# Two-unit quarter products for block 4, a split gate load, and a reordered tail in a one-core hybrid layer

**Profiler page.** The page is one execution under the profiler, slowest core; times in us unless marked ns, Lnnn a source line. Parts: engine busy times, 40 slices in busy tenths (PEclk is TensorE's granted clock), DMA queues, the critical chain, the costliest instruction groups (busy, mean ns, idle before and its releaser), DMA issues.

```text
span 1547.4 us, 23531 instructions
## 1 busy us (share of the span) xinstructions
PE 1275.4 (82%) x9830; PEld 744.1 (48%) x9830; DVE 553.9 (36%) x1226; ACT 326.3 (21%) x749; POOL 49.8 (3%) x101
## 2 busy tenths in 40 slices
PE   7999999999999999977757666757767767766776
PEld 6998888888886569522212212222222222222233
DVE  8565646777644676521111111120111111111213
ACT  2113122444332444311111111111111111110112
POOL 3000000001110000000000000000000000000001
PEclk9999999999999999998888888887897897987988
DMA  9534222223334258899999999999999999999996
GB/s 301 178 109 177 96 83 83 84 83 103 104 104 156 90 218 346 360 432 431 431 430 431 430 433 434 433 430 432 432 429 432 434 433 430 432 432 430 431 432 272
DMA packets 71107, 481.26 MB, mean 311 GB/s; under 512 B 9437, under 2 KB 41078, under 8 KB 57974
## 3 DMA queue, kind: packets, MB, share of 16 engines
q1 hardware_dynamic: 70274, 479.96, 76.2%
q10 hardware_dynamic: 756, 0.19, 0.1%
HBM read 478.04 MB, written 2.10 MB: 310 GB/s over the span
## 4 chain that ended last, share of the span: by engine, by line
PE 52%; DMA 46%; ACT 1%; issue 1%; DVE 1%; ACTq 0%; SPq 0%
DMA ring<-in_moe_w_gate_dram 20%; DMA ring<-in_moe_w_up_dram 15%; PE ps L1147 12%; DMA ring<-in_moe_w_down_dram 10%; PE ps L1427 7%; PE ps L944 5%; PE ps L919 4%; PE ps L1232 4%; PE ps L1344 3%; PE ps L1446 2%; PE ps L1033 2%; PE ps L1176 2%; PE ps L1021 1%; PE ps L1454 1%; PE ps L1402 1%
## 5 line engine op out<-in xcount | busy, mean ns | idle before, releaser
L1427 PE MATMUL ps<-ring,oT 128*32 128x512 f32 x2016 | 331.8, 819 | 231.8 <-DMA ring<-in_moe_w_gate_dram 147.9
L1427 PEld LDWEIGHTS ps<-ring,oT 128*32 128x32 f32 x2016 | 81.1, 144 | 477.7 <-issue 334.0
L2607 DVE TENSOR_TENSOR oT<-oT,ps 128x128 f32<-128x128 f32 x31 | 8.9, 287 | 538.5 <-ACT oT L1920 538.5
L1147 PE MATMUL ps<-xT,ring 128*128 128x256 f32 x768 | 185.1, 388 | 0.0
L1147 PEld LDWEIGHTS ps<-xT,ring 128*128 128x128 f32 x768 | 140.3, 190 | 20.6
L1446 PE MATMUL ps<-ring,oT 128*32 128x512 f32 x992 | 116.2, 610 | 12.2 <-DMA ring<-in_moe_w_down_dram 7.6
L1906 ACT COPY oT<-ps 128x512 f32<-128x512 f32 x32 | 18.7, 585 | 285.8 <-PE ps L1427 285.8
L1911 ACT COPY oT<-ps 128x512 f32<-128x512 f32 x32 | 18.7, 585 | 275.4 <-PE ps L1427 275.4
L1446 PEld LDWEIGHTS ps<-ring,oT 128*32 128x32 f32 x992 | 31.9, 111 | 75.7 <-issue 58.0
L1438 PEld LDWEIGHTS ps<-fold,oT 128*128 128x128 f32 x496 | 57.7, 192 | 19.3 <-issue 19.3
L2624 DVE TENSOR_TENSOR res<-res,ps 128x512 f32<-128x512 f32 x56 | 38.6, 689 | 78.2 <-PE ps L1454 78.2
(11 more groups left out here) (414 smaller groups left out, 1623.0 us busy)
## 6 DMA issues: line engine op xcount, KB each, us to landing
ring<-in_moe_w_gate_dram SPq DMA_DIRECT2D x32, 4096.0 KB, 34.1
ring<-in_moe_w_up_dram SPq DMA_DIRECT2D x31, 4096.0 KB, 32.8
ring<-in_moe_w_down_dram SPq DMA_DIRECT2D x30, 4096.0 KB, 32.6
ring<-in_w_in_dram SPq DMA_DIRECT2D x24, 1024.0 KB, 7.5
ring<-in_w_in_dram SPq DMA_DIRECT2D x32, 768.0 KB, 4.9
ring<-in_w_out_dram SPq DMA_DIRECT2D x16, 1024.0 KB, 5.4
ring<-in_moe_w_down_dram SPq DMA_DIRECT2D x6, 1024.0 KB, 12.2
res<-in_x_dram SPq DMA_DIRECT2D x4, 1024.0 KB, 8.7
```

The source lines that it names most:

```text
L1147: last = mm(ps[:, 6 + (par + c) % 2, 0:S], wv[:, k, c * P:(c + 1) * P], xT[:, kq * KQ + k, :], start=(kq == 0 and k == 0), stop=(kq == 3 a ...
L1427: last = mm(ps[c * B:(c + 1) * B, 1 + j, :], xe[:, par, k, :], w[k], start=(kq == 0), stop=(kq == 3), tile_position=(0, c * B))
```

**Starting point.**

| what | value |
|---|---|
| measured, median of three | 1549.91 us |
| the profiled execution's own time | 1549.41 us |
| its span in the profile | 1547.4 us |
| TensorE busy | 1275.4 us, 82% of the span |
| VectorE busy | 553.9 us, 36% |
| ScalarE busy | 326.3 us, 21% |
| GpSimd busy | 49.8 us, 3% |
| mean granted TensorE clock | 0.911 |
| chain that ended last | PE 52%, DMA 46%, ACT 1%, issue 1%, DVE 1% |
| DMA rate in slices 18 to 39 of 40 | 429 to 434 GB/s |
| last scales by ScalarE, two | 1539.53 us, 2.19 us |
| four output writes issued | 1539.83 us, over 2.93 us |

**Computes.**

```python
xn = rms_norm(h, g_mix)
proj = xn @ w_in                      # 2048 x 6144: q, k, v of attention; r, k, v of RWKV
o_da = diff_attention(dq, dk, dv, lam, ...)
o_rw = rwkv7_time_mix(xn, rr, rk, rv, ...)   # low-rank mixes, decay, a recurrence over tokens
h = h + concatenate([o_da, o_rw]) @ w_out
h = h + hier_moe(rms_norm(h, g_ffn), ...)    # 32 experts, 2 of 8 in one of 4 groups for a token
return rms_norm(h, g_final)

hdn = silu(xblk @ w_gate[e]) * (xblk @ w_up[e])   # one expert
y = hdn @ w_down[e]
```

**Change tried.** Block 4 is computed as units 6 and 7 in the scheme of blocks 1 to 3. VectorE takes the sums of unit 6 ahead of the key norms of pair 0, and those of unit 7 between the decay sums and the factors of pair 0; what follows the factors keeps its order. The sum x1 moves to other memory, x2 and x4 are made a second time for the late units, and the third quarter of block 5's weights goes to a place of its own. The fourth expert matrix (the gate weights of the second expert) is loaded in two halves, the first as soon as the third output unit has read its slots, the second at the time of the whole load before. In the last expert the down products of the last rows move ahead of a scatter, and the last scales of the first columns are made by GpSimd for one tile and by ScalarE for the other, which issues that tile's write itself.

```diff
@@ -167,13 +167,14 @@
         rows_b, q = work(q, P)
         lamrow, q = work(q, 4, 64)
 
-        x1, x2 = (gate.rearrange("p a b -> p (a b)")[:, j * 8 * P:(j + 1) * 8 * P].rearrange("p (k s) -> p k s", k=8)
-                  for j in range(2))
+        x2 = gate[:, 0:4, :].rearrange("p a b -> p (a b)").rearrange("p (k s) -> p k s", k=8)
         x3 = area(attn_area + KT * (64 + 64 + 160), 8, P)[0]
         x4 = work(q, 8, P)[0]
         wsums = res.rearrange("p t d -> p (t d)")
-        w1, w2, w4 = (wsums[:, j * 8 * P:(j + 1) * 8 * P].rearrange("p (k n) -> p k n", k=8) for j in range(3))
-        UNITS_R, PER, X_SUMS = 6, 7, 4
+        w1, w2, w4, x1 = (wsums[:, j * 8 * P:(j + 1) * 8 * P].rearrange("p (k n) -> p k n", k=8) for j in range(4))
+        x2_late, x4_late = (area(attn_area + j * 8 * P, 8, P)[0] for j in range(2))
+        third_quarter = area(attn_area + 2 * 8 * P, KQ, CW)[0]
+        UNITS_R, UNITS_K, PER, X_SUMS = 8, 6, 7, 4
         DONE_R, ADDED_R, SUMS_R = PER * UNITS_R, (PER - 1) * UNITS_R, X_SUMS + 4 * UNITS_R
 
         def wquarters(u):
...
@@ -616,13 +618,21 @@
                     sp.dma_start(eslot[2 * (u % 2) + j].rearrange("p (k n) -> p k n", k=8),
                                  w_in_t[:, 8 * j:8 * j + 8, RW0 + CW + u * S:RW0 + CW + (u + 1) * S]).then_inc(
                                      s_ring[2 * (u % 2) + j], 16)
-            for kq in range(4):
-                sp.wait_ge(u_p, PER * (UNITS_R - 1 + kq // 2))
-                sp.dma_start(eslot[kq].rearrange("p (k n) -> p k n", k=KQ),
-                             w_in_t[:, kq * KQ:(kq + 1) * KQ, RW0 + 4 * CW:RW0 + 5 * CW]).then_inc(s_ring[kq], 16)
+            def load_last_block(kq):
+
+                dst = third_quarter if kq == 2 else eslot[kq].rearrange("p (k n) -> p k n", k=KQ)
+                sp.dma_start(dst, w_in_t[:, kq * KQ:(kq + 1) * KQ, RW0 + 5 * CW:RW0 + 6 * CW]).then_inc(s_ring[kq], 16)
+
+            sp.wait_ge(u_p, PER * (UNITS_R - 1))
+            load_last_block(0)
+            load_last_block(1)
+            sp.wait_ge(u_T, X_SUMS + 4 * (UNITS_R - 1) + 1)
+            sp.wait_ge(u_p, PER * (UNITS_R - 1) + 2)
+            load_last_block(2)
+            sp.wait_ge(u_p, PER * UNITS_R)
+            load_last_block(3)
             for t in range(TT):
                 sp.dma_start(res[:, t, :], x[0, t * P:(t + 1) * P, :]).then_inc(s_x[t], 16)
-            load_rkv(RB - 1)
             with sp.Fori(0, MT) as p:
                 for kq in range(4):
                     sp.wait_ge(s_free, p * 4 + (4 * RB + kq - 3))
@@ -678,9 +688,14 @@
             load_out(0, (2, 3), (2, 3))
             first_chunks(2, 3)
             load_fifth(0, 3)
+            sp.wait_ge(u_T, SUMS_R + 4 * 3)
+            sp.wait_ge(u_p, DONE_R + UNIT * 2 + UP7)
+            halves = (slice(0, MSLOT // 2), slice(MSLOT // 2, MSLOT))
+            fourth = mslot(slot_of(3), 1, MSLOT)[:, 0, :]
+            sp.dma_start(fourth[:, halves[0]], wg_t[:, 1, halves[0]]).then_inc(m_fourth, 16)
             sp.wait_ge(u_T, SUMS_R + 4 * 4)
             sp.wait_ge(u_p, DONE_R + UNIT * 3 + UP7)
-            first_chunks(3, FIRST - 1)
+            sp.dma_start(fourth[:, halves[1]], wg_t[:, 1, halves[1]]).then_inc(m_ring[slot_of(3)], 16)
             load_fifth(3, 4)
             sp.wait_ge(m_lg, 1)
             load_fifth(4, 6)
@@ -726,13 +741,13 @@
                         for j in range(CHUNKS):
                             load_chunk(USLOTS[j], bass.ds(e, 1), j, m_more)
                     sp.sem_inc(m_turn, 1)
-            for n in range(2 * TT):
+            for n in range(2 * TT - 1):
                 t = n // 2
                 if n % 2 == 0:
                     sp.wait_ge(m_fo, t + 1)
                     cols = slice(HD, D)
                 else:
-                    sp.wait_ge(m_fa, t + 1)
+                    sp.wait_ge(m_hp, TT + 1)
                     cols = slice(0, HD)
                 sp.dma_start(out[0, t * P:(t + 1) * P, cols], hg[:, t, cols]).then_inc(s_out, 16)
             sp.wait_ge(s_out, 16 * 2 * TT)
@@ -857,6 +872,9 @@
             for t in range(TT):
                 pool.wait_ge(m_hg, t + 1)
                 g.tensor_tensor(hg[:, t, 0:HD], res[:, t, 0:HD], gfin[0], ALU.mult).then_inc(m_hp, 1)
+            pool.wait_ge(m_rc, 1)
+            pool.wait_ge(m_hp, TT)
+            g.tensor_scalar(hg[:, 0, 0:HD], hg[:, 0, 0:HD], rs2[:, 0:1], None, ALU.mult).then_inc(m_hp, 1)
 
 
         @block.tensor
...
@@ -913,18 +931,14 @@
                             pe.wait_ge(s_xT, 4)
                         if kq == 0 and c == 3:
                             pe.wait_ge(s_xTa, 4)
-                        if kq == 0 and outs:
-                            pe.wait_ge(s_l3, 2 * MT + MT // 2 + c + 1)
                         for k in range(KQ):
                             last = mm(ps[:, c, 0:S], wv[:, k, c * P:(c + 1) * P], xT[:, kq * KQ + k, :],
                                       start=(kq == 0 and k == 0), stop=(kq == 3 and k == KQ - 1))
                         if kq == 3 and c < 3:
                             last.then_inc(s_pr, 1)
                     last.then_inc(s_free, 1)
-                    if outs and kq == 0:
-                        key_sums()
-
-            def rkv_unit(u, fold=False):
+
+            def rkv_unit(u, fold=False, outs=False):
 
                 w11, w12, w21, w22 = wquarters(u)
                 landed = 16 * (u // 2 + 2)
@@ -932,6 +946,8 @@
                 def product(i, left, right):
 
                     n = PER * u + i
+                    if outs and i < 4:
+                        pe.wait_ge(s_l3, 2 * MT + MT // 2 + n % 4 + 1)
                     if n < 4:
                         pe.wait_ge(s_prA, 4 + n + 1)
                     else:
@@ -952,16 +968,20 @@
                     mm(ps[:, 6, 0:S], foldr[:, :], tgp, start=True, stop=True).then_inc(s_l1, 1)
                 pe.wait_ge(s_ring[2 * (u % 2) + 1], landed)
                 product(1, w12, xquarter(1, 0))
+                if outs:
+                    key_sums()
                 pe.wait_ge(u_T, X_SUMS)
                 pe.wait_ge(u_T, X_SUMS + 4 * u + 1)
                 product(2, w1, x1)
                 pe.wait_ge(u_T, X_SUMS + 4 * u + 2)
-                product(3, w2, x2)
+                if u >= UNITS_K:
+                    pe.wait_ge(u_S, 2)
+                product(3, w2, x2 if u < UNITS_K else x2_late)
                 pe.wait_ge(u_T, X_SUMS + 4 * u + 3)
                 product(4, w4, xquarter(1, 1))
                 pe.wait_ge(u_T, X_SUMS + 4 * u + 4)
                 product(5, w21, x3)
-                product(6, w22, x4)
+                product(6, w22, x4 if u < UNITS_K else x4_late)
 
             rkv_block(0)
             rkv_unit(0)
@@ -986,8 +1006,6 @@
             last.then_inc(s_l1, 1)
             rkv_unit(4, fold=True)
             rkv_unit(5)
-            pe.sem_inc(s_free, 12)
-            pe.sem_inc(s_pr, 9)
             pe.wait_ge(s_lora2, 16 * 7)
             pe.wait_ge(s_la, 5)
             for half in range(2):
@@ -996,7 +1014,7 @@
                     if half == 1:
                         pe.wait_ge(s_l3, i + 5)
                     elif i >= 4:
-                        pe.wait_ge(u_r, ADDED_R - (i == 4))
+                        pe.wait_ge(u_r, (PER - 1) * UNITS_K - (i == 4))
                     rows = (slice(0, 64), slice(64, 128))[j]
                     mm(ps[:, bank, 0:S], (w2s, a2s)[j][:, m * P:(m + 1) * P], tta[rows, :], start=True,
                        stop=True).then_inc(s_l2, 1)
@@ -1008,7 +1026,10 @@
                     m, bank = 4 * half + i, 4 * (1 - half) + i
                     rows = slice(32 * i, 32 * (i + 1))
                     mm(ps[:, bank, 0:S], g2b[rows, half * P:(half + 1) * P], tgb[rows, :], start=False, stop=True).then_inc(s_l2, 1)
-            rkv_block(4, outs=True)
+            rkv_unit(6, outs=True)
+            rkv_unit(7)
+            pe.sem_inc(s_free, 16)
+            pe.sem_inc(s_pr, 12)
             heads = [slice(0, L), slice(L, P)]
 
             def products(q, par):
@@ -1171,7 +1192,7 @@
                         pe.wait_ge(s_nst, c + 3)
                     else:
                         pe.wait_ge(s_prA, 4 * RB + c - 1)
-                wv = eslot[kq].rearrange("p (k n) -> p k n", k=KQ)
+                wv = third_quarter if kq == 2 else eslot[kq].rearrange("p (k n) -> p k n", k=KQ)
                 for k in range(KQ):
                     last = mm(ps[:, 6 + c % 2, 0:S], wv[:, k, c * P:(c + 1) * P], xT[:, kq * KQ + k, :],
                               start=(kq == 0 and k == 0), stop=(kq == 3 and k == KQ - 1))
...
@@ -1516,11 +1537,10 @@
                 last_scatter(0, 0, 4)
                 pe.wait_ge(m_last[1], 16)
                 last_down(1, (0, 1), 2)
+                landed(2)
+                last_down(1, (2, 3), 2).then_inc(m_read, 1)
                 pe.wait_ge(m_hg, 1)
                 last_scatter(0, 1, 4)
-                landed(2)
```

(41 more changed lines are left out.)

**Predicted.** TensorE in program order was taken to set the pace up to about 640 us, the expert weights from there. Sum: 1549.9 + 9 - 1.3 = 1557.6 us; predicted 1557.5 us, between 1553 and 1561.5 us, slower at 0.87.

**Effect.** Run time went up by 0.55%.

The kernel after takes 1557.77 us (median of five runs, 1556.58 to 1558.26) against 1548.79 us for the kernel before on the same chip: a ratio of 1.0055, with a 95% interval of 1.0044 to 1.0066. The change makes the kernel slower by 0.4 to 0.7%.

The account below looks back on a forecast made before the run.

Parts of the forecast that it names:

- The block itself: Block 4 as two units: 2.5 us less products, against 0.8 us late sums and 0.6 us banks' order; about 1 us sooner.
- The masks 19 us behind the block, with 9 us of other work for TensorE: After block 4: VectorE's masks end 19 us behind it, TensorE has about 9 us other work, so it stalls nearly 10 us.
- No later slack takes it back: Behind the stall for the masks: no later slack recovers it, so the net is about 9 us late.
- The early half of the gate weights: Load queue before the sixth expert load: fills 4.9 us of quiet queue, which then runs dry before that issue; worth nothing.
- The tail: End of the kernel: gains about 1.3 us, 0.3 us by the products' order and 1 us by the spread last scales.
- a stall of nearly 10: TensorE ahead of the product that needs the masks: waits for VectorE's masks for nearly 10 us.

**Why the prediction was right, and which of its terms were not.**

**The main cause.** The kernel is slower because VectorE, which works in program order, was tied to the products of the two new units, whose results it adds, while 3.7 us of factors and 12.5 us of other work still stood behind its last addition and ahead of the masks: products of the first pair of heads, masked by VectorE, that TensorE needs for its next step, the bonus product. TensorE waits 9.76 us for those masks, where it did not wait before, and its clock falls in the wait, which costs 2.1 us more. With VectorE's program alone reordered, so that its key norms and plain factors run in the waits of the unit products, the wait is 1.98 us and the kernel takes 1546.99 us instead of 1557.77. With block 4 a plain block again it takes 1546.96 us.

Lengths of stretches from the profiles, each the difference of two starts in TensorE's or the sync engine's timeline, in us; the last column is the kernel after with only VectorE's order changed.

| stretch | before | after | VectorE reordered |
|---|---|---|---|
| start to the first product of block 0 | 15.44 | 14.49 | 15.16 |
| to the first low-rank product | 119.41 | 120.04 | 119.94 |
| to block 4 or unit 6 | 9.63 | 10.15 | 10.14 |
| to block 5 (block 4 or units 6 and 7) | 31.16 | 28.53 | 28.54 |
| to the bonus product (the wait) | 9.00 | 19.37 | 11.14 |
| to the first inverse step (the clock) | 3.97 | 6.16 | 4.09 |
| to the sixth expert load | 451.44 | 451.43 | 451.41 |
| to the last expert's up product | 881.85 | 879.76 | 880.42 |
| to the end | 25.50 | 24.87 | 24.76 |

In the kernel before, the rows of block 4, block 5 and the first inverse step:

```profile
144.48 7.14 PE L919 MATMUL ps<-xT,ring 128*128 128x256 f32 x32 [0.53 <-ACT ring L1684]
...
175.64 3.62 PE L1176 MATMUL ps<-xT,ring 128*128 128x256 f32 x16
...
188.61 0.77 PE L1033 MATMUL ps<-oT 64*64 64x80 f32 x16
```

Between the kernels before and after, all rows but the first add up to +8.35 us; the medians differ by 8.98. The first row varies from execution to execution (14.49 to 16.38 us in six profiles) and says nothing of the change.

- **The block itself.** The forecast had 2.5 us less of products against 0.8 us for two sums that are made a second time and 0.6 us for the order in which the result banks come free, 1 us net. Measured: the block is 2.63 us shorter, and the stretches in which those two terms lie are 0.63 and 0.52 us longer, 1.5 us net. Right in kind, each part within 0.2 us. Its 3.6 us for two products of quarters is the distance between starts (125.82 to 129.40 in the kernel before); the 3.74 us of the row shown is their length, which overlaps the next ones.
- **The masks 19 us behind the block, with 9 us of other work for TensorE.** Measured: the bonus product that needs them comes 19.37 us behind the start of block 5, before 9.00, with a wait of 9.76. This step carried the verdict and held. It came from counting, in the order of the program, what VectorE still had to do behind its last addition: 3.7 us of factors, 9.4 us of work for pairs 1 and 2, 3.2 us of mixing, 2.9 us of masks (173.49, 177.15, 186.51, 189.68 and 192.53 in its timeline).
- **No later slack takes it back.** Held: from the first inverse step to the sixth expert load it is 451.4 us in all three kernels, so what was lost ahead of that stretch came through to the expert loads in full.
- **The clock behind the wait was not in the forecast.** In the kernel after the granted clock is 0.50 behind the idle 9.76 us, and sixteen matmul instructions take 5.21 us instead of 3.62. With the wait filled by 22 products that nobody reads the clock stays at 1.00 and they take 3.62 us. That is 2.1 us of the loss that the forecast missed. The Trainium skill, "TensorE: Matmul & The Clock Gate", "Part 1: The HAM clock gate", gives the array two clocks, 1.2 GHz when it has been idle and 2.4 GHz when it is busy; the rows of this wait agree, 0.50 and then 1.00.
- **The early half of the gate weights was forecast as worth nothing, and is worth 2.0 us.** The mechanism was right: the queue runs dry ahead of the sixth load's bytes, whose issue TensorE sets, so that most of the 4.9 us filled is lost again. The size was off: the forecast left out what still stood in the queue when the sixth load was issued. In the kernel before, the loads issued from 623.70 to 629.81 us are 7.6 MB, and the rates of the stretches from 622 to 640 us add up to 6.3 MB, so that by estimate 1.3 MB, 3 us at 430 GB/s, still stood ahead of it. In the kernel after nothing does, and about 1 us passes between the issue at 650.17 and the first bytes, which leaves 2. With the matrix loaded whole again the stage from the sixth load to the last up product took 881.8 us, with the halves 879.8; in the kernel with VectorE reordered, which has the halves too, it took 880.4.
- **The tail was forecast at 1.3 us and gave 0.6 us.** The order of the products brought VectorE's second reciprocal 0.7 us closer to the last up product (17.14 us behind it instead of 17.82). The spread of the scales gave nothing up to the last write's issue: GpSimd's scale took 3.94 us and ended last. That price stood in the kernel before, where GpSimd took 0.92 us to add one value for each row to 128x256, a quarter of the size; four times that is 3.7 us. The last issue stands 20.86 us behind the up product in both kernels (1542.76 - 1521.90 and 1550.79 - 1529.93). What ends the span 0.6 us sooner behind that issue was not tried apart.

That the time was forecast at 1557.5 us and came at 1557.77 is in part luck. Of the change, the forecast had +7.7 us; the stretches of the profiles add up to +8.35 and the medians differ by 8.98. Inside it errors cancel: 0.5 us too little gain for the block, 0.4 us too little for the later bonus product (10.37 us later, forecast as a stall of nearly 10), 2.1 us too little for the clock, 2.0 us too little gain for the halves, 0.7 us too much for the tail. And it started from 1549.91 us, a median of three, where five executions of the kernel before give 1548.79, 1.1 us less.

What stays open is whether the units can be worth anything. With VectorE reordered they are 1.6 us shorter from the first product to block 5, and the way to the bonus, with the wait of 1.98 us that remains, is 2.1 us longer. Up to the sixth load that kernel still loses 0.65 us (625.26 us from the first product of block 0, before 624.61). Its time, 1546.99 us, and that of the plain block with the same loads and tail, 1546.96 us, are the same; so what both gain over the kernel before, about 2 us, is the halves and the tail, not the units.

**What to carry to other kernels.**

When a product is replaced by fewer products with sums on another engine, the price is not only the sums: the engine that adds moves in step with TensorE, and all that stands behind its last addition in program order moves behind the block. Count that queue up to the next result that TensorE needs, and put into the waits between the additions whatever doesn't depend on them. Here that won back the loss and no more. A wait of TensorE of some 10 us is to be charged with the clock that it loses as well, here 2.1 us on 9.8.

**What the runs showed of the hardware that was not expected.**

- GpSimd took 3.94 us to multiply 128x1024 float32 values by one factor for each row, in each of the five profiles with the new tail, and 2.37 us to multiply two such tensors in the kernel after. The kernel before shows the slower rate as well: 0.92 us to add one value for each row to 128x256 (eight instructions), and 0.61 us for a copy of 128x512. In the last scales, VectorE's second operation took 1.95 us beside GpSimd's and 1.28 us in the kernel before, where GpSimd had ended:

```profile
1545.87 1.28 DVE L2791 SCALAR_TENSOR_TENSOR ring<-res,small,wk 128x1024 f32<-128x1024 f32 x1
1545.93 3.94 POOL L877 TENSOR_SCALAR ring<-ring,small 128x1024 f32<-128x1024 f32 x1 [0.55 <-DVE small L2789]
...
1547.26 1.95 DVE L2791 SCALAR_TENSOR_TENSOR ring<-res,small,wk 128x1024 f32<-128x1024 f32 x1
```

  VectorE's first scale starts just ahead of GpSimd's and is not slowed; its second, which starts in the middle of it, is. The Trainium skill, "SBUF — State Buffer", "SBUF: two separate sides", says that VectorE operations with two inputs in SBUF and a GpSimd operation that reads SBUF share a port pair, which the one that starts first holds for its whole instruction while the other blocks. The rows fit that in part: VectorE's second scale is slower, but it ended at 1549.21 and GpSimd's at 1549.87, so it did not wait for GpSimd's to end. No run here has GpSimd's scale without VectorE's beside it.
- The granted clock can fall without a long wait. In the one profile of the plain block with the new tail it was 0.50 from 630 to 632 us, where TensorE had had waits of no more than 0.7 us in the products just ahead, and the router's twenty filler instructions took 6.23 us; in the kernel after, with the same waits, they took 4.56. What made it fall in that execution is not shown.
